# Spreading the gates of two token pairs at once in front of every second weight chunk of a product-key expert layer

**Trace summary.** One profiled execution on the slowest core, in us unless ns is written; L12 is line 12 of the kernel. 1 busy time (PEld: TensorE's weight loads), 2 busy tenths in 40 slices (PEclk: granted clock), 3 DMA queues, 4 the chain that ended last, 5 costly groups with the idle time before them and its releaser, 6 DMA issues.

```text
span 2185.8 us, 41303 instructions
## 1 busy us (share of the span) xinstructions
PE 2128.4 (97%) x13474; PEld 1983.1 (91%) x13474; DVE 1609.3 (74%) x2656; ACT 1120.9 (51%) x1867; POOL 545.7 (25%) x403
## 2 busy tenths in 40 slices
PE   7999999999999999999999999999999999999997
PEld 6888888889988998888999999999999999899996
DVE  6555566667777889996777888887777776777776
ACT  5444455446454554555555555555555555555454
POOL 0000000000002001127999996332111110211110
PEclk9999999999999999999999999999999999999999
DMA  5655544445555555556666666898877776677773
GB/s 213 243 186 191 182 165 154 146 152 202 183 186 210 171 177 183 183 202 214 217 214 220 212 216 254 308 317 301 287 278 267 268 261 220 234 274 270 265 268 130
DMA packets 134460, 482.17 MB, mean 221 GB/s; under 512 B 15423, under 2 KB 18239, under 8 KB 134007
## 3 DMA queue, kind: packets, MB, share of 16 engines
q1 hardware_dynamic: 115958, 414.27, 54.2%
q0 software_dynamic: 18432, 67.12, 8.4%
HBM read 477.09 MB, written 4.24 MB: 220 GB/s over the span
## 4 chain that ended last, share of the span: by engine, by line
PE 55%; DVE 4%; issue 3%; ACT 1%; POOL 1%; DVEq 0%; ACTq 0%; POOLq 0%
PE ps L1861 19%; PE ps L1600 15%; PE ps L1865 10%; PE ps L1607 8%; PE ps L1848 3%; DVE lo L1000 1%; POOL one_j L594 1%; ACT hi L620 1%; DVE found_ij L1372 0%; DVE best_s L1351 0%; DVE best_j L1348 0%; DVE upper L1006 0%; DVE best_j L1354 0%; DVE x L1588 0%; PE ps L1917 0%
## 5 line engine op out<-in xcount | busy, mean ns | idle before, releaser
L1000 DVE TENSOR_TENSOR lo<-raw,hi 128x1024 fp32r<-128x1024 f32 x760 | 949.9, 1251 | 484.2 <-PE ps L1600 146.9
L620 ACT CAST hi<-raw 128x1024 fp32r<-128x1024 f32 x760 | 794.7, 1051 | 367.5 <-DMA raw<-w_down 143.0
L1600 PE MATMUL ps<-move_u,hi 128*128 128x448 f32 x2048 | 454.5, 370 | 0.0
L1861 PE MATMUL ps<-act_now,hi 128*128 128x448 f32 x2048 | 442.6, 367 | 0.4 <-issue 0.4
L1861 PEld LDWEIGHTS ps<-act_now,hi 128*128 128x128 f32 x2048 | 377.2, 189 | 26.8 <-issue 0.7
L1600 PEld LDWEIGHTS ps<-move_u,hi 128*128 128x128 f32 x2048 | 374.0, 190 | 24.7
L1600 PE MATMUL ps<-move,hi 128*128 128x512 f32 x1536 | 381.2, 397 | 10.7 <-ACT hi L620 10.0
L1600 PEld LDWEIGHTS ps<-move,hi 128*128 128x128 f32 x1536 | 282.6, 190 | 64.9 <-issue 9.9
L628 ACT COPY upper<-ps 128x224 f32<-128x224 f32 (+1 forms) x224 | 80.0, 357 | 485.6 <-PE ps L1600 485.3
L594 POOL TENSOR_SCALAR one_j<-iota,j_t,gate_t 128x128 f32<-128x128 f32 x224 | 295.7, 1326 | 10.6 <-PE ps L1848 8.9
L1607 PE MATMUL ps<-move_u,lo 128*128 128x224 f32 x2048 | 267.3, 278 | 14.7 <-DVE lo L1000 14.6
(11 more groups left out here) (194 smaller groups left out, 1710.0 us busy)
## 6 DMA issues: line engine op xcount, KB each, us to landing
raw<-w_u SPq DMA_DIRECT2D x256, 512.0 KB, 3.4
raw<-w_down SPq DMA_DIRECT2D x256, 512.0 KB, 3.5
raw<-w_qk SPq DMA_DIRECT2D x68, 512.0 KB, 3.3
raw<-w_gate SPq DMA_DIRECT2D x64, 512.0 KB, 3.3
raw<-w_out SPq DMA_DIRECT2D x32, 512.0 KB, 3.3
raw<-w_pq SPq DMA_DIRECT2D x32, 512.0 KB, 4.1
raw<-w_v SPq DMA_DIRECT2D x28, 512.0 KB, 3.3
raw<-w_o SPq DMA_DIRECT2D x24, 512.0 KB, 3.3
```

The costliest lines, as they stand in the source:

```text
L620: nc.scalar.copy(hi[slot][:], raw[slot][:]).then_inc(hi_ready, 1)
L1000: nc.vector.tensor_tensor(lo[s % LOS][:], raw[s % RAW][:], hi[s % RAW][:].bitcast(F32), ALU.subtract).then_inc(lo_ready, 1)
L1600: ins = nc.tensor.matmul(ps[bank][:, 0:2 * w], hi[slot][:, col:col + P], m, start=begins, stop=ends)
L1861: return nc.tensor.matmul(ps[d][:, 0:2 * TD], hi[s % RAW][:, d * P:(d + 1) * P], act_now[s % ACTS][:], start=begins, stop=ends)
```

**Old kernel.**

- median of 3 runs: 2187.15 us (2185.96 to 2187.82)
- the profiled execution, its time: 2187.54 us
- its span in the trace: 2185.8 us
- TensorE matmul busy: 2128.4 us (97%)
- VectorE busy: 1609.3 us (74%)
- ScalarE busy: 1120.9 us (51%)
- GpSimd busy: 545.7 us (25%)
- chain that ended last: TensorE 55%, VectorE 4%, issue 3%, GpSimd 1%

**Reference program.**

```python
q = (t @ w_pq).reshape(n_tok, PEER_HEADS, 2, PEER_QDIM // 2)
sc = jnp.einsum('thcd,hckd->thck', q, sub_keys)
top_s, top_i = lax.top_k(sc, PEER_TOPK)
...
gate = jax.nn.softmax(best_s, axis=-1)
u = expert_u[ib]
a = jax.nn.gelu(jnp.einsum('thkd,td->thk', u, tb), approximate=False)
vv = expert_v[ib]
return jnp.einsum('thk,thkd->td', (gb * a).astype(vv.dtype), vv)
```

**Patch.** The spread moves from the front of each chunk to the front of every second one and then does two pairs of tokens. Two pairs share a PSUM bank (four banks hold eight pairs instead of four). one_i has two buffers instead of one and one_j four instead of two, in SBUF space that is unused there. VectorE's products lag two pairs behind instead of one; the first block that a pair's gates are copied to is counted accordingly. TensorE's code of the stage is two bodies ahead of a loop of two bodies, instead of one ahead of a loop of one.

```diff
@@ -100,16 +100,22 @@
 
 SPREAD_BANKS = (2, 3, 4, 7)
 SPREADS = len(SPREAD_BANKS)
+TOGETHER = 2
+
+
+def spread_at(n):
+
+    return SPREAD_BANKS[n // TOGETHER % SPREADS], n % TOGETHER * 2 * P
 
 
 def pairs_before(j):
 
-    return min(max(0, 2 * (j - J_KEPT) + 1), PAIRS)
+    return min(max(0, 2 * (j - J_KEPT)), PAIRS)
 
 
 def blocks_before(n):
 
-    return J_KEPT + (n + 1) // 2
+    return J_KEPT + n // 2 + 1
 
 
 H2_0 = 2 * BODY
@@ -272,8 +278,9 @@
         one_at = misc[0]
         gate_t = small("gate_t", [P, T])
         rstd_in = nc.alloc_sbuf_tensor_at("rstd_in", [P, T], F32, offset=one_at)
-        one_i = small("one_i", [P, 2, P])
-        one_j = [small(f"one_j{i}", [P, 2, P]) for i in range(2)]
+        one_i = [small("one_i0", [P, 2, P]), at("one_i1", MOVE + 28 * KB, [P, 2, P])]
+        one_j = ([small(f"one_j{i}", [P, 2, P]) for i in range(2)]
+                 + [at(f"one_j{2 + i}", MOVE + (29 + i) * KB, [P, 2, P]) for i in range(2)])
         g_final = small("g_final", [P, KT])
 
 
@@ -588,10 +595,10 @@
             for n in range(PAIRS):
                 if n % BODY == 2:
                     gather("u_rows", n // BODY + 3)
-                if n >= 2:
-                    pool.wait_ge(gates_spread, n - 1)
+                if n >= 2 * TOGETHER:
+                    pool.wait_ge(gates_spread, n - 2 * TOGETHER + 1)
                 for t in (2 * n, 2 * n + 1):
-                    ins = nc.gpsimd.tensor_scalar(one_j[n % 2][:, t % 2, :], iota128[:], j_t[:, t:t + 1], gate_t[:, t:t + 1],
+                    ins = nc.gpsimd.tensor_scalar(one_j[n % 4][:, t % 2, :], iota128[:], j_t[:, t:t + 1], gate_t[:, t:t + 1],
                                                   ALU.is_equal, ALU.mult)
                 ins.then_inc(one_j_ready, 1)
             pool.wait_ge(gates_spread, PAIRS)
@@ -887,16 +894,20 @@
                 t = 2 * pairs_before(j)
                 a.wait_ge(block_summed, j + BLOCK0["u"] + 3)
                 if t < TD:
-                    nc.scalar.activation(act[:, j, t:TD], upper[e][:, t:TD], ACT.Gelu)
+                    ins = nc.scalar.activation(act[:, j, t:TD], upper[e][:, t:TD], ACT.Gelu)
+                if t == 0:
+                    ins.then_inc(act_ready, 1)
+                    return
                 nc.scalar.activation(upper[e][:, 0:t], upper[e][:, 0:t], ACT.Gelu).then_inc(act_ready, 1)
 
             def keep_gates(it, s):
 
                 n = (it - U0) * BODY + s
                 j = blocks_before(n)
-                a.wait_ge(gates_spread, n + 1)
+                bank, col = spread_at(n)
+                a.wait_ge(gates_spread, n - n % TOGETHER + TOGETHER)
                 nc.scalar.copy(act[:, j:NK, 2 * n:2 * n + 2].rearrange("p j u -> p u j"),
-                               ps[SPREAD_BANKS[s]][:, 0:2 * P].rearrange("p (u j) -> p u j", u=2)[:, :, j:NK]
+                               ps[bank][:, col:col + 2 * P].rearrange("p (u j) -> p u j", u=2)[:, :, j:NK]
                                ).then_inc(g_copied, 1)
                 if s == 0:
                     gelu_split(it * 2 - 1, 1)
@@ -1445,31 +1456,35 @@
                 if s == 3:
                     v.wait_ge(found_turned, 3)
                     v.wait_ge(iota_ready, 2)
-                    ones_of(0, 0)
+                    for n in range(TOGETHER):
+                        ones_of(n)
                 dots_at(it, s)
 
 
-            def ones_of(it, s):
-
-                n = it * BODY + s
-                if n:
-                    v.wait_ge(gates_spread, n)
+            def ones_of(n):
+
+                if n >= TOGETHER:
+                    v.wait_ge(gates_spread, n - TOGETHER + 1)
                 x = ps[5][:, 2 * n:2 * n + 2].unsqueeze(2).to_broadcast([P, 2, P])
-                nc.vector.tensor_tensor(one_i[:], x, iota128[:].unsqueeze(1).to_broadcast([P, 2, P]), ALU.is_equal
+                nc.vector.tensor_tensor(one_i[n % 2][:], x, iota128[:].unsqueeze(1).to_broadcast([P, 2, P]), ALU.is_equal
                                         ).then_inc(one_i_ready, 1)
 
             def gated_of(n):
 
                 j = blocks_before(n)
-                v.wait_ge(g_copied, n + 1)
+                bank, col = spread_at(n)
+                v.wait_ge(g_copied, n - n % TOGETHER + TOGETHER)
                 v.wait_ge(act_ready, j)
                 a2 = act[:, 0:j, 2 * n:2 * n + 2].rearrange("p j u -> p u j")
-                nc.vector.tensor_tensor(a2, a2, ps[SPREAD_BANKS[n % SPREADS]][:, 0:2 * P].rearrange("p (u j) -> p u j", u=2)[:, :, 0:j],
+                nc.vector.tensor_tensor(a2, a2, ps[bank][:, col:col + 2 * P].rearrange("p (u j) -> p u j", u=2)[:, :, 0:j],
                                         ALU.mult).then_inc(gated, 1)
 
             def multiplied_of(j, e, t=TD):
 
                 v.wait_ge(act_ready, j + 1)
+                if t == 0:
+                    v.sem_inc(multiplied, 1)
+                    return
                 row = pick1(act, j)
                 nc.vector.tensor_tensor(row[:, 0:t], row[:, 0:t], upper[e][:, 0:t], ALU.mult).then_inc(multiplied, 1)
 
@@ -1484,22 +1499,21 @@
                 if s == 3:
                     multiplied_of(it * 2, 0)
 
-            def spread_gates(it, s, last=False):
-
-                g = it - U0
-                if not (last and s == 3):
-                    ones_of(g if s < 3 else g + 1, (s + 1) % BODY)
+            def spread_gates(it, s):
+
+                n = (it - U0) * BODY + s
+                if n + TOGETHER < PAIRS:
+                    ones_of(n + TOGETHER)
                 keep_u(it, s)
-                if g or s:
-                    gated_of(g * BODY + s - 1)
+                if n >= TOGETHER:
+                    gated_of(n - TOGETHER)
                 multiply_split(it, s)
                 dots_at(it, s)
 
             body("u", UR, divide)
             body("u", UR + 1, first_ones)
-            for it in range(U0, UG - 1):
+            for it in range(U0, UG):
                 body("u", it, spread_gates)
-            body("u", UG - 1, lambda it, s: spread_gates(it, s, last=True))
 
             def act_lo_of(it, s, j):
 
@@ -1509,8 +1523,8 @@
 
             def keep_and_multiply(it, s):
                 keep_u(it, s)
-                if it == UG and s == 0:
-                    gated_of(PAIRS - 1)
+                if it == UG and s < TOGETHER:
+                    gated_of(PAIRS - TOGETHER + s)
                 multiply_u(it, s)
                 dots_at(it, s)
                 if it == CHUNKS["u"] // BODY - 1 and s >= 2:
@@ -1838,20 +1852,28 @@
 
             body("u", UR + 1)
 
-            def spread_gates(it, s):
-                n = (it - U0) * BODY
-                pe.wait_ge(one_i_ready, n + (s + 1))
-                pe.wait_ge(one_j_ready, n + (s + 1))
-                if not (isinstance(it, int) and it == U0):
-                    pe.wait_ge(gated, n + (s + 1 - SPREADS))
-                for u in range(2):
-                    ins = nc.tensor.matmul(ps[SPREAD_BANKS[s]][:, u * P:(u + 1) * P], one_i[:, u, :], one_j[s % 2][:, u, :],
-                                           start=True, stop=True)
-                ins.then_inc(gates_spread, 1)
+            def spread_gates(k):
+                def f(it, s):
+                    if s % TOGETHER:
+                        return
+                    n = (it - U0) * BODY
+                    for m in range(s, s + TOGETHER):
+                        bank, col = spread_at(k * BODY + m)
+                        pe.wait_ge(one_i_ready, n + (m + 1))
+                        pe.wait_ge(one_j_ready, n + (m + 1))
+                        if not (isinstance(it, int) and it < U0 + 2):
+                            pe.wait_ge(gated, n + (m + 1 - 2 * BODY))
+                        for u in range(2):
+                            ins = nc.tensor.matmul(ps[bank][:, col + u * P:col + (u + 1) * P], one_i[m % 2][:, u, :],
+                                                   one_j[m % 4][:, u, :], start=True, stop=True)
+                        ins.then_inc(gates_spread, 1)
+                return f
             pe.wait_ge(experts_ready, 2)
-            body("u", U0, before=spread_gates)
-            with pe.Fori(U0 + 1, UG) as it:
-                body("u", it, before=spread_gates)
+            for k in range(2):
+                body("u", U0 + k, before=spread_gates(k))
+            with pe.Fori(1, (UG - U0) // 2) as two:
+                for k in range(2):
+                    body("u", two * 2 + (U0 + k), before=spread_gates(k))
             with pe.Fori(UG, CHUNKS["u"] // BODY) as it:
                 body("u", it)
             pe.drain().then_inc(move_free, 1)
```

**Predicted.** The prediction took GpSimd (11.7 us per four chunks, TensorE 11.5) as the bound: 8.9 us of waits removed, stage end moving from about 1341.7 to 1334 us, about 8 us less, giving 2179.5 us, range 2170 to 2189.

**After the run.** The kernel now needs 1.9% more time.

| | before | after |
|---|---|---|
| median | 2187.49 us (2185.96 to 2188.92, 4 runs) | 2229.57 us (2227.17 to 2232.79, 4 runs) |
| span of the profiled execution | 2185.8 us | 2225.4 us |
| first to last spread | 999.7 to 1338.9 us, 339.2 us | 1003.8 to 1378.1 us, 374.3 us |

The ratio is 1.0194, with a 95% interval of 1.0179 to 1.021: the changed kernel is slower by 42 us. Line 594 of before is now 601 (one_j), 1848 is 1867 (the spread), 574 is 581 (the gather), 1426 is 1437 (the dot), 1458 is 1469 (one_i), 1000 is 1011 (the low part), 1467 is 1479 (the product with the gates), 1600 is 1614 and 1607 is 1621 (matmuls with hi and lo).

The account below looks back on a forecast made before the run.

Parts of the forecast that it names:

- a gain of about 8 us: Whole kernel: 8.9 us of GpSimd waits saved, less the cost of two chunks following the last one_j.
- Four one_j buffers take away GpSimd's waits: expert_u stage: with four buffers GpSimd no longer idles 8.9 us behind the spread, so its run ends near 1328 us.
- a gather as 1.09 us of work: expert_u stage: one gather per four pairs, counted as 1.09 us within GpSimd's 11.7 us.
- The last two pairs come together: End of expert_u stage: two chunks instead of one follow the last one_j, 1328 + 0.75 + 5.03 = 1334 us.
- GpSimd, the slower engine, then sets the pace: expert_u stage after the change: GpSimd's 11.7 us per four pairs bounds it, against TensorE's 11.5 us.
- TensorE's term: expert_u stage, four chunks: four times 2.52 us plus four spreads of 0.36 us, 11.5 us.
- the 11.7 predicted: expert_u stage: GpSimd's time for four pairs, eight one_j of 1.32 us and one gather of 1.09 us.
- some 13 us in front of the spreads: expert_u stage before the change: time TensorE was said to lose waiting in front of the spread.
- A gain of up to 16 us: expert_u stage: if one_j gets shorter, TensorE's 11.5 us bound it and the gain reaches 16 us.
- a rival in which a denser VectorE makes one_j longer: expert_u stage: one_j's mean rises 5%, adding 15 us on GpSimd, 2194 us; any slower outcome given 0.13.
- Spreading every second chunk takes away half of TensorE's switches: expert_u stage: double spreads halve TensorE's switches, but GpSimd then sets the pace; no separate gain stated.
- TensorE's pace behind the stretch: After the last spread: 2.52 us per chunk is TensorE's own pace and stays.

**Why the prediction was wrong.**

The prediction was 2179.5 us, a gain of about 8 us; the changed kernel took 2229.57 us, 42 us more than before.

**The main cause.** For the spread, TensorE's matmuls that make the gates of a pair of tokens, GpSimd writes two one_j. Among these it also issues gathers of rows, each of which needs VectorE's dot over an earlier gather to be done, and while one gather waits all that follows it in GpSimd's order waits too. With four one_j buffers GpSimd ran ahead into that wait (102 us idle in front of the gathers between the first and the last spread), and because two pairs are now spread at once, four one_j and not two had to follow the gather before TensorE could go on. Spread, chunk, low part, dot, gather, four one_j and spread again became a closed loop, for most of the stretch of 13.9 us for four chunks, in which TensorE has 11.8 us of work; its idle time in front of the spread rose from 5.3 to 42.4 us. With the gather issued two pairs later and all else of the change in place the kernel took 2181.37 us; with the dot two chunks earlier instead, 2183.47 us. With the gather one pair earlier and nothing else changed, the kernel before went from 2187.79 to 2251.57 us.

**"Four one_j buffers take away GpSimd's waits": this step failed.** They took away the 8.9 us of waiting for the spread, and put 102 us of waiting for the dot in its place. The prediction counted a gather as 1.09 us of work, and not as an instruction that waits. That no wait for the dot stood in the gather's row before (4.5 us idle, all of it "issue") only meant that GpSimd always arrived late enough. How late can be read from the timeline of the kernel before (start us, us, operation):

```profile
1171.82 0.08 DVE L1426 DVE_READ_ACCUMULATOR2_ANT dots<- 128x1 f32 x1
...
1173.70 1.03 POOL L574 DMA_INDIRECT rows<-u_rows,idx  x1 [0.16 <-issue]
```

The dot ended at 1171.9 and the gather began at 1173.7 us: 1.8 us of slack. The 8.9 us of waiting that the buffers took away, and the two more pairs that GpSimd may be ahead (5.3 us of its work), are both more than this slack.

**"The last two pairs come together": right, but used at the end of the stretch only.** The prediction counted that two chunks instead of one follow the last one_j (2.5 us; the trace has 2.3). That TensorE needs two more one_j at every even chunk, so that two more of them stand between gather and spread in every group of four, was left out. It is this that closes the loop: with four buffers alone, where only two one_j lie between the gather and the next spread, GpSimd also stood idle in front of its gathers, 36 us between the first and the last spread, and the kernel took 2178.56 us.

**"GpSimd, the slower engine, then sets the pace": wrong, since TensorE's term was too small.** In the changed kernel the loop sets the pace. With the gather issued later the loop is open, and the prediction's two terms can be read: GpSimd did 28 groups of eight one_j, with the gathers between them, in 329 us without waiting for dot or spread, 11.75 us each, and the 11.7 predicted were right. But TensorE needed 11.84 us for four chunks, and not 11.5: from the second double spread on they followed each other at 5.92 us, without a wait for one_j. The 11.5 came from the pace behind the stretch (2.52 us for a chunk) and 0.36 us from a spread to the next matmul; a spread in fact lengthens a chunk by 0.44 us, to 2.96. So TensorE sets the pace there, by a little. Nor had it lost some 13 us in front of the spreads of the kernel before, as the prediction read from the row of its weight loads: its matmuls stood idle there for 5.3 us, and the whole stretch took 10.6 us more than its 111 chunks at 2.96 us (339.2 against 328.6). A gain of up to 16 us, which the prediction held possible, was not there to be had.

The mean of one_j is no fixed cost: 1.32 us before, 1.01 us in the changed kernel, 1.32 us again with the gather later or the dot earlier, where GpSimd hardly pauses. The forecast of a rival in which a denser VectorE makes one_j longer (2194 us) did not come true in any of them.

**"Spreading every second chunk takes away half of TensorE's switches": nothing gained.** Two chunks with one double spread take 5.92 us (changed kernel with the gather later), two chunks with a single spread each take 5.92 us as well (kernel before with four buffers alone).

**What held.** The size of what the buffers can give, about 8 us, was right: 6 us with the gather later, 9 us with the buffers alone. That was in part luck, since the 8 us were counted on GpSimd and TensorE sets the limit. TensorE's pace behind the stretch did not change.

What is left open: early in the stretch the loop takes less (gathers at 1019.14 and 1031.48 us, 12.3 us apart) than later (13.9 us); why it lengthens was not tried. The 3.5 us that the profiled execution lost ahead of the stage were not traced either; in the profiled executions of the four other kernels the stage began as late (at 785.6 to 786.6 us, against 782.8 in the kernel before), and one of these differs from the kernel before only by the gather's place, so most of the 3.5 us is a difference between executions and not the change's doing.

**What to carry to other kernels.**

Before giving an engine more buffers, list every instruction in its queue, not only those that fill the buffers, and read for each wait by how much it is met at present: a wait that costs nothing in the profile may be met by 1.8 us, and an engine that runs ahead by more than that stands in it with all that follows in its order. Then sum the loop that this closes, instruction by instruction over the engines, and compare it with the work of the engine that sets the end. If it comes out longer, move the waiting instruction behind the work that is needed sooner, or its releaser ahead: the gather one pair earlier cost the kernel before 64 us, and two pairs later it gave the changed kernel back 48.

**What the runs showed of the hardware.**

GpSimd's 128x128 tensor_scalar takes 0.78 us at least and up to 3.1 us. In the kernel before, one that began as VectorE's dot did, with the low-part subtraction behind that, took 2.95 us (timeline: start us, us, operation):

```profile
1158.72 2.95 POOL L594 TENSOR_SCALAR one_j<-iota,j_t,gate_t 128x128 f32<-128x128 f32 x1
1158.81 1.21 DVE L1426 CUSTOM_DVE_ANT_0 rows<-rows,h_rows 128x1024 f32<-128x1024 f32 x1
```

It ended at 1161.67 us. The dot and the subtraction both read two tensors from SBUF. The Trainium skill, page "SBUF — State Buffer", section "Who interferes with whom", says that a VectorE instruction with two SBUF inputs contends with a GpSimd instruction that reads SBUF; these rows agree. One at 1185.28 us of the changed kernel, while VectorE stood idle, took 0.79 us. So the time of one_j depends on when it runs: in the changed kernel half of them took 0.79 us or less, while the four behind a gather, which decide, took 5.06 us together.

The gather itself took 1.03 us in the kernel before at 1173.70 us, and 1.77 us when it began right behind the dot, beside the low-part subtraction that VectorE does next. So the gather inside the loop is also 0.7 us longer; that the subtraction is what lengthens it was not tried.

That everything behind a waiting gather stands still, though its inputs are ready, is seen in the 3.91 us in front of the gather at 1189.97 us. The Trainium skill, page "Trainium Architecture — The Big Picture", section "Inside one NeuronCore", says that each engine has an instruction stream of its own and that engines meet only through semaphores; the trace agrees, as the one_j behind the gather, which need nothing from it, went no further until VectorE's dot had released it.
